# Half of a down product by seven half-size products, in 128-column matmuls

## The edit

The first group of the two (outputs 0 to 511) is computed by a seven-product scheme for 2 x 2 blocks in place of eight half-size products. The outputs are split into two halves of 256, the 256 tokens into two halves of 128, and the hidden tiles of each weight tile into even and odd ones. Each of the seven products then has 11 pairs of tiles by 2 output tiles by 128 tokens: 154 matmuls of 128 columns. For every weight tile VectorE makes four sums of weights (three of them in place in the slot) and GpSimd four sums of activations. After the last weight tile ScalarE copies one bank, and VectorE combines the seven banks and adds the results to the stream. The second group stays as it was. The context tokens' norm moves from beside the first group to beside the second.

```diff
@@ Linear.tensor
+            if gi == 1 and groups[0]["kind"] == "S":
+                groups[0]["product"].wait_emptied(pe)
...
+                    if g["kind"] == "S":
+                        last = g["product"].chunk(pe, i - self.start[gi])
@@ Linear.vector
+            if g["kind"] == "S":
+                g["product"].vector(dve, self).then_inc(self.evs["vector"].sem, 1)
+                continue
...
+class SevenDown:
+    def product(self, pe, c, p, a, b):
+        n = self.n_tok
+        for j in range(2):
+            for k in range(self.pairs(c)):
+                last = self.nc.tensor.matmul(self.bank(p)[:, j * n:(j + 1) * n], a[:, k, j * P:(j + 1) * P], b[:, k],
+                                             start=c == 0 and k == 0 and j == 0, stop=c == self.n - 1 and k == self.pairs(c) - 1 and j == 1)
...
+    def chunk(self, pe, c):
+        self.product(pe, c, "1", self.A(c, 0, 0), self.B(c, 0, 0))
+        self.product(pe, c, "2", self.A(c, 0, 1), self.B(c, 1, 0))
+        pe.wait_ge(self.wsum.sem, self.wsum.at(4 * c + 1))
+        pe.wait_ge(self.tsum.sem, self.tsum.at(4 * c + 1))
+        self.product(pe, c, "5", self.S1(c), self.T(c, 1))
+        pe.wait_ge(self.wsum.sem, self.wsum.at(4 * c + 3))
+        pe.wait_ge(self.tsum.sem, self.tsum.at(4 * c + 2))
+        self.product(pe, c, "6", self.A(c, 0, 0), self.T(c, 2))
+        pe.wait_ge(self.tsum.sem, self.tsum.at(4 * c + 3))
+        self.product(pe, c, "7", self.A(c, 1, 0), self.T(c, 3))
+        pe.wait_ge(self.wsum.sem, self.wsum.at(4 * c + 4))
+        self.product(pe, c, "3", self.A(c, 0, 1), self.B(c, 1, 1))
+        pe.wait_ge(self.tsum.sem, self.tsum.at(4 * c + 4))
+        return self.product(pe, c, "4", self.A(c, 1, 1), self.T(c, 4))
+
+    def wait_emptied(self, pe):
+        pe.wait_ge(self.copied.sem, self.copied.at(1))
+        pe.wait_ge(self.added.sem, self.out("t"))
+
+    def weight_sums(self, dve, c):
+        nc = self.nc
+        self.pr.wait_tile(dve, self.base + c)
+        if c:
+            dve.wait_ge(self.made.sem, self.number(c - 1, "5"))
+        nc.vector.tensor_tensor(self.S1(c), self.A(c, 1, 0), self.A(c, 1, 1), ALU.add).then_inc(self.wsum.sem, 1)
+        nc.vector.tensor_tensor(self.A(c, 1, 0), self.A(c, 0, 0), self.A(c, 1, 0), ALU.subtract).then_inc(self.wsum.sem, 1)
+
+    def weight_sums_in_place(self, dve, c):
+        nc = self.nc
+        dve.wait_ge(self.made.sem, self.number(c, "1"))
+        dve.wait_ge(self.wsum.sem, self.wsum.at(4 * c + 1))
+        nc.vector.tensor_tensor(self.A(c, 0, 0), self.S1(c), self.A(c, 0, 0), ALU.subtract).then_inc(self.wsum.sem, 1)
+        dve.wait_ge(self.made.sem, self.number(c, "2"))
+        dve.wait_ge(self.wsum.sem, self.wsum.at(4 * c + 3))
+        nc.vector.tensor_tensor(self.A(c, 0, 1), self.A(c, 0, 1), self.A(c, 0, 0), ALU.subtract).then_inc(self.wsum.sem, 1)
+
+    def token_sums(self, pool, lin, c):
+        nc = self.nc
+        if c >= 2:
+            pool.wait_ge(lin.used.sem, lin.used.at(c - 1))
+        b11, b12, b21, b22 = self.B(c, 0, 0), self.B(c, 0, 1), self.B(c, 1, 0), self.B(c, 1, 1)
+        nc.gpsimd.tensor_tensor(self.T(c, 1), b12, b11, ALU.subtract).then_inc(self.tsum.sem, 1)
...
+    def vector(self, dve, lin):
+        nc, side = self.nc, lin.side
+        halves = [(s, half) for s in lin.sums[0] for half in range(2)]
+        for c in range(self.n):
+            self.weight_sums_in_place(dve, c)
+            if c + 1 < self.n:
+                self.weight_sums(dve, c + 1)
...
+        dve.wait_ge(self.copied.sem, self.copied.at(1))
+        dve.wait_ge(self.made.sem, self.number(end, "2"))
+        add(self.c[0], product("2"), self.p1)
+        dve.wait_ge(self.made.sem, self.number(end, "6"))
+        add(self.u, product("6"), self.p1)
+        dve.wait_ge(self.added.sem, self.out("u"))
+        add(self.t, product("5"), self.u)
+        self.add_out(dve, 0, 0, 0).then_inc(self.added.sem, 1)
...
@@ block_one
-        return [F(D_FF, at(hidden), {"vector": self.residual(0, LAT)}), F(D_FF, at(hidden), {"vector": self.residual(1, LAT, added=added)})]
+        return [dict(kind="S", rows=D_FF, hidden=hidden, toks=parts, out_rows=own, gates=None, evac=("vector",)),
+                F(D_FF, at(hidden), {"vector": self.residual(1, LAT, added=added)})]
@@ block_two
-            down[-2 if ctx else -1]["beside"] = [ctx_norm]
+            down[-1]["beside"] = [ctx_norm]
...
                 @block.vector
                 def _(dve):
+                    if ctx:
+                        halved.weight_sums(dve, 0)
                     entry.set_gains(dve, (0, 1) if ctx else (0,))
                     last.vector(dve)
...
                 @block.gpsimd
                 def _(pool):
+                    if ctx:
+                        halved.token_sums(pool, last, 0)
                     prep.gpsimd(pool)
                     last.gpsimd(pool)
```

More of the change, by code:

```diff
@@ L1305, in tensor @@
                     w = pr.slot(i)
-                    if g["kind"] == "F":
+                    if g["kind"] == "S":
+                        last = g["product"].chunk(pe, i - self.start[gi])
+                    elif g["kind"] == "F":
                         late = self.heads.LATE if self.heads and gi == 0 else ()
@@ L1351, in gpsimd @@
     def gpsimd(self, pool):
-        if self.side:
+        if self.groups[0]["kind"] == "S":
+            self.groups[0]["product"].gpsimd(pool, self)
+        elif self.side:
             self.side.load(pool)
@@ L1392, in scalar @@
         for gi, g in enumerate(self.groups):
+            if g["kind"] == "S":
+                g["product"].scalar(act)
+                continue
             for norm in g.get("beside", ()):
@@ L1767, in close, with __init__, share, pairs @@
         self.pr.arena.free("sum165", "sum16", "product1_0", "product1_1", *(f"up{q}" for q in range(4)))
+class SevenDown:
+    ORDER = ("1", "2", "5", "6", "7", "3", "4")
+    SIGNALLED = ORDER[:-1]
+    SUMS = ("11", "u", "t", "11 put", "22", "u3", "22 put", "12", "21", "12 put")
+    BANK = {"1": 4, "2": 5, "5": 6, "6": 0, "7": 1, "3": 2, "4": 3}
+    def __init__(self, pr, hidden, toks, rows, gates):
+        self.pr, self.nc, self.hidden, self.toks, self.rows, self.gates = pr, pr.nc, hidden, toks, rows, gates
+        self.n_tok = toks[0].stop - toks[0].start
+        self.base = pr.taken
+        self.n = -(-D_FF // (TILE_K * P))
+        n = 2 * self.n_tok
+        self.first = pr.arena.take("down_sum", 2, SEQ)
+        self.last_out = pr.arena.take("down_out", n)
+        c = pr.counted
+        self.made, self.copied = c("out_tile_made").part(len(self.SIGNALLED) * self.n), c("out_tile_emptied_by_scalar").part(1)
+        self.added = c("out_tile_emptied_by_vector").part(len(self.SUMS))
+        self.wsum, self.tsum = c("w_summed").part(4 * self.n), c("tokens_ready").part(4 * self.n)
+    def share(self, squares):
+        n = 2 * self.n_tok
+        flat = squares.rearrange("p k n t -> p (k n t)")
+        self.p1, self.u, self.t, out = (flat[:, i * n:(i + 1) * n] for i in range(4))
+        self.c = [out, self.last_out]
+    def pairs(self, c):
+        return min(TILE_K, D_FF // P - TILE_K * c) // 2
+    def number(self, c, p):
+        return self.made.at(len(self.SIGNALLED) * c + self.SIGNALLED.index(p) + 1)
+    def out(self, what):
+        return self.added.at(self.SUMS.index(what) + 1)
+    def A(self, c, out, k):
+        return self.pr.slot(self.base + c)[:, k:2 * self.pairs(c):2, out * SEQ:(out + 1) * SEQ]
+    def S1(self, c):
+        return self.first[:, 0:self.pairs(c)]
+    def B(self, c, k, tok):
+        a = TILE_K * c
+        return self.hidden[:, a + k:a + 2 * self.pairs(c):2, self.toks[tok]]
+    def T(self, c, i):
+        flat = self.pr.hT[:, 4 * (c % 2) + i - 1, 0:self.pairs(c) * self.n_tok]
+        return flat.rearrange("p (k t) -> p k t", t=self.n_tok)
+    def bank(self, p):
+        return self.pr.bank[self.BANK[p]]
+    def product(self, pe, c, p, a, b):
[4 more added lines that the diff above has]
+                                             start=c == 0 and k == 0 and j == 0, stop=c == self.n - 1 and k == self.pairs(c) - 1 and j == 1)
+        if p in self.SIGNALLED:
+            last.then_inc(self.made.sem, 1)
+        return last
+    def chunk(self, pe, c):
[37 more added lines that the diff above has]
+        nc.gpsimd.tensor_tensor(self.T(c, 1), b12, b11, ALU.subtract).then_inc(self.tsum.sem, 1)
+        pool.wait_ge(self.tsum.sem, self.tsum.at(4 * c + 1))
+        nc.gpsimd.tensor_tensor(self.T(c, 2), b22, self.T(c, 1), ALU.subtract).then_inc(self.tsum.sem, 1)
+        nc.gpsimd.tensor_tensor(self.T(c, 3), b22, b12, ALU.subtract).then_inc(self.tsum.sem, 1)
+        pool.wait_ge(self.tsum.sem, self.tsum.at(4 * c + 2))
+        nc.gpsimd.tensor_tensor(self.T(c, 4), b21, self.T(c, 2), ALU.subtract).then_inc(self.tsum.sem, 1)
+    def gpsimd(self, pool, lin):
+        side, halves = lin.side, 2 * len(lin.sums[0])
+        if side:
```

(61 more changed lines are left out.)

## The computation

```python
def conv_ffn(f, w_gate, w_up, conv_w, conv_b, w_down):
    S = f.shape[1]
    a = f @ w_gate
    ap = jnp.pad(a, ((0, 0), (CONV_WIDTH - 1, 0), (0, 0)))
    conv = conv_b
    for tap in range(CONV_WIDTH):
        conv = conv + ap[:, tap:tap + S] * conv_w[tap]
    return (jax.nn.silu(conv) * (f @ w_up)) @ w_down
...
    h = h + conv_ffn(rmsnorm(h, g_ffn[l]), w_gate[l], w_up[l], conv_w[l], conv_b[l], w_down[l])
```

## Baseline

| | before |
|---|---|
| median of 3 runs | 2594.42 us |
| lowest to highest | 2592.91 to 2601.33 us |
| profiled execution, its own time | 2596.51 us |
| span of its trace | 2594.3 us |
| granted TensorE clock, mean | 0.993 of full speed |
| PE busy | 2502.3 us (96%), 24405 matmul records |
| VectorE busy | 1083.2 us (42%) |
| ScalarE busy | 407.2 us (16%) |
| GpSimd busy | 183.1 us (7%) |

### Profiler output for the unedited kernel

How to read it: one execution, slowest core, us unless ns; L and a number is a source line. 1 busy time by engine, 2 the same in 40 slices (tenths; PEclk the granted TensorE clock), 3 DMA queues, 4 the chain that set the end, 5 groups by cost and what they waited for, 6 DMA issues and landing times. The chain is left out here.

```text
span 2594.3 us, 55089 instructions
## 1 busy us (share of the span) xinstructions
PE 2502.3 (96%) x24405; PEld 1596.2 (62%) x24405; DVE 1083.2 (42%) x2172; ACT 407.2 (16%) x929; POOL 183.1 (7%) x209
## 2 busy tenths in 40 slices
PE   8999999999998899999999998899999999999998
PEld 6658988864556578887487557745343443434534
DVE  3684467325776466785833675431001010010102
ACT  1320100112353320000002434220000000000000
POOL 1000000000003101211100003120000000000000
PEclk9999999999999999999999999999999999999999
DMA  9445466522220114443743240489999999999997
GB/s 337 151 163 178 135 223 226 176 90 97 81 75 4 37 64 136 142 145 112 241 162 123 88 123 4 159 331 377 416 414 411 417 409 417 411 411 416 410 417 277
DMA packets 189501, 584.10 MB, mean 225 GB/s; under 512 B 26000, under 2 KB 41100, under 8 KB 172890
## 3 DMA queue, kind: packets, MB, share of 16 engines
q1 hardware_dynamic: 162899, 511.16, 52.2%
q0 software_dynamic: 16016, 59.04, 6.4%
q10 hardware_dynamic: 10359, 10.47, 1.3%
HBM read 570.89 MB, written 9.76 MB: 224 GB/s over the span
## 5 line engine op out<-in xcount | busy, mean ns | idle before, releaser
L3306 PE MATMUL bank<-work 128*32 128x512 f32 (+1 forms) x4608 | 437.9, 539 | 1.8 <-DMA work<-in_moe_w_up 1.5
L1323 PE MATMUL bank<-normed,weight_ring 128*128 128x256 f32 (+2 forms) x1760 | 360.9, 365 | 5.0 <-PEq L2835 2.2
L1323 PEld LDWEIGHTS bank<-normed,weight_ring 128*128 128x128 f32 x1760 | 307.5, 191 | 55.5 <-issue 16.7
L3306 PEld LDWEIGHTS bank<-work 128*32 128x32 f32 x4608 | 150.2, 110 | 283.8 <-issue 277.2
L1323 PE MATMUL bank<-work,weight_ring 128*128 128x256 f32 (+2 forms) x1104 | 281.9, 415 | 4.4 <-PEq L3029 2.2
L746 PE MATMUL bank<-normed,weight_ring 128*128 128x256 f32 (+1 forms) x832 | 266.2, 480 | 0.0
L1323 PEld LDWEIGHTS bank<-work,weight_ring 128*128 128x128 f32 x1104 | 208.1, 191 | 74.7 <-issue 52.2
L256 DVE SCALAR_TENSOR_TENSOR work<-work,small 128x512 f32<-128x512 f32 x336 | 239.6, 754 | 18.0 <-DMA work<-in_mod_w 11.3
L3525 DVE TENSOR_TENSOR work<-bank,work 128x512 f32<-128x512 f32 (+1 forms) x48 | 27.0, 617 | 509.9 <-PE bank L3306 509.9
L746 PEld LDWEIGHTS bank<-normed,weight_ring 128*128 128x128 f32 x832 | 158.8, 192 | 106.1 <-issue 94.1
L3320 PE MATMUL bank<-work 128*32 128x256 f32 x3072 | 167.4, 379 | 0.0
(11 more groups left out here) (392 smaller groups left out, 2424.3 us busy)
## 6 DMA issues: line engine op xcount, KB each, us to landing
work<-in_moe_w_gate SPq DMA_DIRECT2D x64, 1024.0 KB, 19.4
work<-in_moe_w_down SPq DMA_DIRECT2D x64, 1024.0 KB, 13.8
work<-in_mod_w POOLq DMA_DIRECT2D x48, 1024.0 KB, 5.7
work<-in_moe_w_up SPq DMA_DIRECT2D x64, 768.0 KB, 14.2
weight_ring<-in_w_in SPq DMA_DIRECT2D x40, 1024.0 KB, 5.5
weight_ring<-in_moe_w_up SPq DMA_DIRECT2D x32, 1024.0 KB, 22.3
work<-in_moe_w_up SPq DMA_DIRECT2D x32, 1024.0 KB, 21.6
weight_ring<-in_moe_w_down SPq DMA_DIRECT2D x32, 1024.0 KB, 18.5
```

What stands on the lines that cost most here:

```text
L1323: last = nc.tensor.matmul(self.banks(gi)[j][:, to], w[:, k, j * P:(j + 1) * P], a, start=k0 + k == 0, stop=k0 + k == final)
L3306: last = nc.tensor.matmul(self.bank[3 * up + a][g * R:(g + 1) * R, 0:n].rearrange("p (b j) -> p b j", j=R), xg[:, a, k], w[:, g], start=k ...
```

## Measured

About level: a run takes 0.26% more time than it did.

The time went up: a median of 2601.59 us in 20 runs, against 2594.89 us in 20 runs of the kernel before. The ratio is 1.0026, 95% interval 1.0018 to 1.0033. So the median rose by 6.7 us (4.7 to 8.6 us by the interval), where the prediction had it fall by 0.6 us.

A forecast was written before the change was run, and what follows sets the result against it. It took TensorE to set the pace where the change acts. Saving 3.2 us, less 2.2 us of wait at the start and 0.4 us at the hand-over, gave 0.6 us faster: 2593.8 us, range 2589.5 to 2600.

The forecast's parts named there:

- The saving by 128-column matmuls: First group: 308 records of 128 columns at 0.114 us replace 176 of 256 columns, about 3.2 us faster.
- The wait at the start: First weight tile: third weight sum ready some 4.9 us after the start, so TensorE waits 2.2 us for it.
- Slow sums in every tile: Each weight tile: VectorE-GpSimd contention doubles sums, TensorE waits about 2 us in six; about 2605 us (slower: 0.08).
- The hand-over of 0.4 us and the norm: Between groups: 0.4 us for VectorE's sums; norm beside second group has room, VectorE busy there only 4.99 us.

## Afterwards

### Why the prediction was wrong

The kernel became 0.26% slower (2601.59 us against 2594.89 us). The main cause is a hold of TensorE in the first weight tile: VectorE's 16 gains (small instructions for block two's first norm) stand ahead of the third weight sum, on which product 6 waits, and GpSimd's sums of activations, new in this place, stretched those gains from 2.18 to 6.20 us. Product 6 began 9.03 us after the group's start, where 2.68 us would have done, and TensorE then worked at half clock for nearly all the rest of that tile. The tile took 15.51 us instead of 6.26 us. Of the loss of 9.25 us, 6.35 us go to the hold (4.75 us of them idle time) and 2.9 us to the clock behind it, while fewer matmul columns saved 3.7 us over the group. The two groups of the down product together rose from 76.48 to 82.08 us.

- **The saving by 128-column matmuls: right in kind, a little small.** The prediction took 0.114 us a record and a gain of 3.2 us. At full clock a record took 0.112 us (6.26 us for 56), and the group would take 34.4 us against 38.5 us of before, of which 0.4 us is the norm that only moved: 3.7 us. Its figure for the group before, 38.8 us, was the length of a window that reached 0.3 us into the second group; that made up for part of the slower record. With the gains put off and TensorE's idle time at the block's end filled, the two groups did take 73.26 us, 3.2 us less than before.
- **The wait at the start: the step that failed.** The prediction said that the third weight sum is ready 4.9 us after the start and that TensorE waits 2.2 us for it. It put the gains and the two small products behind them at 2.5 us, their length in the kernel before, where GpSimd had only memsets to do. Measured, 6.5 us passed from the first gain to the third weight sum, the sum was ready 9.0 us after the start, and product 6, which waits for it, started 6.35 us late. With GpSimd held back until the third sum was made, the same 16 instructions took 2.64 us and the wait was 2.54 us, near the predicted one; put beside GpSimd's sums of later tiles they took 5.39 us and caused a wait of 2.57 us there; after the first group, with GpSimd idle, they took 2.17 us. The Trainium skill, page "SBUF — State Buffer", section "Who interferes with whom", says that VectorE in a two-port mode and GpSimd share one pair of ports to SBUF as an exclusive lock, that whichever comes second is blocked for the other's whole instruction, and that `tensor_scalar`, the gains' instruction, can enter such a mode. The traces agree on the blocking: the median gain took 0.77 us beside GpSimd's sums of 0.72 us, and 0.25 us in the kernel before. No run shows which mode the gains were in.
- **The clock: a term that was missing.** The prediction priced a wait at its length. Here the wait of 4.75 us was followed by a stretch at a granted clock of 0.50 (1.2 GHz), in which 16 records took 3.57 us, twice their time at full clock; over the 32 records behind the wait this cost 2.9 us. Behind the waits of 2.57 and 2.54 us of the two runs above, the same 32 records lost 1.7 us each time. With 20 extra matmuls in the wait and nothing else changed, the clock stayed at 1.00 (2.4 GHz), and the group fell from 43.66 to 40.86 us. The clock was also at 0.50 in the group's first records, ahead of the wait; that cost nothing of its own, for in the run with the wait filled these records ran at full clock, and product 6 still began 9.0 us after the start. The Trainium skill, page "TensorE: Matmul & The Clock Gate", section "What's actually happening", says that the clock has these two levels and is set by how busy TensorE was. The traces show the two levels, and a fall in or behind each of the three waits that were left idle. They do not show how much idle time it takes: at the group's start, behind 2.12 to 2.13 us without work, the clock fell in two of seven traces.
- **Slow sums in every tile: the named way to the other side, right in mechanism, wrong in place.** VectorE's sums of 512 values did slow from 0.69 to as much as 1.23 us beside GpSimd. But in the second to the sixth tile nothing waited for them: TensorE was busy throughout in the windows of those tiles (6.25 of 6.25 us in the second). The contention did its harm once, on instructions that are not even part of the new product.
- **The hand-over of 0.4 us and the norm: as expected or better.** No wait stands between the groups in the trace. With the norm alone moved beside the second group the kernel took 1.0000 of before (0.9991 to 1.0010).

What stays open: with the gains put off until after the first group, and no other edit, the two groups took 2.0 us less than before in the trace, yet the time was 1.0012 (1.0000 to 1.0024), with a mean granted clock of 0.9926 in the timed executions against 0.9947. With seven matmuls more in the idle end of the block ahead it was 0.9988 (0.9978 to 0.9997). But the same seven matmuls gave the kernel before 1.0011 (1.0000 to 1.0023), with its two groups unchanged at 76.48 us. Where in the program the clock was lost in the timed executions is not known, since they have only a mean. The traces point away from the two groups: outside them the program took 2512.0 to 2520.5 us in the six traces with seven products and 2514.1 to 2517.8 us in the three without, the shortest at a mean clock of 0.997 and the longest at 0.991. So nothing outside the groups is seen to become slower by the change, and the spread there is larger than a saving of 2 or 3 us. That the hold and the low clock behind it cost the first tile 9.25 us is measured, in one trace; whether the idle end of the block ahead costs the seven-product form more than it costs the old one was not settled.

### What to carry to other kernels

Before work is given to GpSimd beside VectorE, look at what VectorE does in that stretch on the path that TensorE waits for, small instructions too, and take their time from a stretch in which GpSimd reads SBUF at the same time. A wait of TensorE of a few microseconds should be priced at more than its length: here waits of 2.5 to 4.75 us cost 1.7 to 2.9 us more through the clock behind them. Idle time is not the whole length of a hold either: compare when the held work begins with when it could have begun. Where a saving is 0.1% to 0.2%, the order of a few small instructions at the start of a stage can be worth more than the saving itself.

### What the runs showed of the hardware that was not expected

- Sixteen VectorE instructions on 2 values a partition took 2.17 us with GpSimd idle and 6.20 us beside its sums and memsets. Beside memsets alone, in the kernel before, they took 2.18 us. GpSimd slows as well: its sum of 256 values took 0.72 us alone and up to 1.22 us beside VectorE's sums.
- The times of executions of one kernel go with the mean granted clock: in the kernel after, from 0.994 at a span of 2593.1 us to 0.988 at 2607.6 us. Whether the clock fell at one place also differed: at the start of the first group it fell in two of seven traces, after the same idle time of 2.12 to 2.13 us. A comparison at the level of 0.1% is also one of clocks.
